# Modulation units from a ring of four buffers, and the attention mask added by VectorE, in a four-layer transformer kernel

## The edit

Late units 9 to 15 now use four buffers: the two slots of `ada_w` and two of the areas, which two depends on the layer's mixer (`late_place`). The loads of a layer are issued as 9 to 12 together and 13 to 15 behind the next weight load (in the last layer 13 and 14, then 15). In the two linear layers the units run as 9 to 12 after projection unit 0 and 13 to 15 after unit 1, where 11 to 14 stood inside unit 1 before. The last layer's places on TensorE stay. In attention the two mask products by the identity, for pairs with 512 keys, are left out, and VectorE adds the mask to both banks in one instruction ahead of the maximum.

```diff
@@ -479,6 +479,15 @@
         early_done = lambda l, u: ADA_UNITS * l + u + 1
         late_done = lambda l, u: ADA_UNITS * l + 2 * ADA_EARLY + u + 1
         early_half = lambda l, u: ada_half(l, u % 2, slice(u // 2 * ADA_N, (u // 2 + 1) * ADA_N))
+        late_areas = lambda l: {"gdn": (2, 3), "gla": (4, 5), "attn": (5, 6)}[KIND[l]]
+
+        def late_place(l, u):
+
+            a, b = late_areas(l)
+            slots = (0, 1) + (None,) * 7 + (0, 1, None, None, 0, 1, None)
+            areas = (None, None) + tuple(range(7)) + (None, None, a, b, None, None, a)
+            return slots[u], areas[u]
+
         late_half = lambda l, u: early_half(l, 2 * ADA_EARLY + u)
 
         block = ctx.enter_context(nc.Block())
@@ -511,9 +520,12 @@
             def load_late(l, *units):
 
                 for u in units:
-                    slot = (u - ADA_RING) % 2
-                    eng.wait_ge(ada_done, late_done(l, u - 2 if u - 2 >= ADA_RING else slot))
-                    eng.dma_start(k4(ada_w[:, slot, :]), late_half(l, u)).then_inc(ada_loaded[slot], 16)
+                    slot, area = late_place(l, u)
+                    eng.wait_ge(ada_done, late_done(l, u - 4 if u - 4 >= ADA_RING else slot if area is None else area + 2))
+                    if area is None:
+                        eng.dma_start(k4(ada_w[:, slot, :]), late_half(l, u)).then_inc(ada_loaded[slot], 16)
+                    else:
+                        eng.dma_start(k4(ada_area[area][:]), late_half(l, u)).then_inc(ada_area_loaded[area], 16)
 
             eng.dma_start(con[:], a["consts"]).then_inc(s_con, 16)
             eng.dma_start(sink[:].rearrange("p a b -> p (a b)"),
@@ -550,7 +562,7 @@
                     for n in range(2 if l == 0 else 0, 6):
                         load(column(a["attn_w_qkv"][slot], n * 256), shared=last(l) and n >= 3)
                         if last(l):
-                            load_late(l, *{1: (9, 10), 2: (11, 12), 3: (13, 14), 4: (15,)}.get(n, ()))
+                            load_late(l, *{1: (9, 10, 11, 12), 2: (13, 14), 3: (15,)}.get(n, ()))
                     wo = a["attn_w_o"][slot]
                 if l == 0:
                     eng.wait_ge(ada_done, sp.next(ada_done, ADA_SLOTS))
@@ -564,19 +576,19 @@
                     w = a["gdn_w_in"][0]
                     for n in PROJ[:2]:
                         load(column(w, n * 256))
-                    load_late(l, 9, 10)
+                    load_late(l, 9, 10, 11, 12)
                     eng.wait_ge(u_ready, sp.next(u_ready, KT))
                     sp.skip(u_ready, -KT)
                     eng.dma_start(tw[:], w[:, 4096:].rearrange("(k p) n -> p k n", p=P)).then_inc(tail_loaded, 16)
                     for p in range(2, 16):
                         load(column(w, PROJ[p] * 256))
-                        load_late(l, *{2: (11, 12), 3: (13, 14, 15)}.get(p, ()))
+                        load_late(l, *{2: (13, 14, 15)}.get(p, ()))
                     wo = a["gdn_w_o"][slot]
                 if KIND[l] == "gla":
                     w = a["gla_w_in"][0]
                     for n in range(2):
                         load(column(w, n * 256))
-                    load_late(l, 9, 10)
+                    load_late(l, 9, 10, 11, 12)
                     eng.wait_ge(w2_zero, sp.next(w2_zero))
                     eng.dma_start(ctw[:], w[:, 3072:].rearrange("(k p) n -> p k n", p=P)).then_inc(tail_loaded, 16)
                     for z in range(2):
@@ -584,7 +596,7 @@
                     eng.dma_start(cw2[32:33, :], a["gla_gate_b"].rearrange("o z d -> o (z d)")).then_inc(w2_loaded, 16)
                     for n in (2, 3, 8, 9, 10, 11, 4, 5, 6, 7):
                         load(column(w, n * 256))
-                        load_late(l, *{2: (11, 12), 3: (13, 14, 15)}.get(n, ()))
+                        load_late(l, *{2: (13, 14, 15)}.get(n, ()))
                     wo = a["gla_w_o"][slot]
                 for n in range(2 if l == 0 else 0, 4):
                     load(column(wo, n * 256), shared=last(l) and n == 3)
@@ -1308,12 +1320,7 @@
                             for m in range(2):
                                 r = 64 * m
                                 mm = eng.matmul(bank[2 * (i % 2) + m][:, c:c + 256], aq[r:r + 64, t, qt * P:(qt + 1) * P],
-                                                akd[r:r + 64, t // 2, c:c + 256], start=True, stop=(qt < 2 or c == 0))
-                        if qt >= 2:
-                            c = 384 if qt == 2 else 256
-                            for m in range(2):
-                                mm = eng.matmul(bank[2 * (i % 2) + m][:, c:c + P], ident, con[:, K_AM + (qt - 2) * P:K_AM + (qt - 1) * P],
-                                                start=False, stop=True)
+                                                akd[r:r + 64, t // 2, c:c + 256], start=True, stop=True)
                         mm.then_inc(score_ready, 1)
                     if i - 3 == len(pairs):
                         eng.wait_ge(pts_ready, pe.next(pts_ready, 2))
@@ -1385,7 +1392,6 @@
             def late_beside(l):
 
                 return {0: u_tile,
-                        1: late_inside(l, {1: (11,), 2: (12,), 4: (13,), 6: (14,)}),
                         2: lambda k: k == 4 and ada_columns(late_bank(l), ADA_LATE)}
 
             def linear_attention(l):
@@ -1396,9 +1402,9 @@
                     column_unit(u_hi, u_lo, (0, 1) if n % 2 == 0 else (2, 3), slice(0, TOK), first=inside.get(n))
                     if n == 0:
                         tail_rows()
-                        ada_late(l, 9, 10)
+                        ada_late(l, 9, 10, 11, 12)
                     if n == 1:
-                        ada_late(l, 15)
+                        ada_late(l, 13, 14, 15)
                     if n == 2:
                         eng.wait_ge(mod_ready, pe.next(mod_ready))
                         eng.wait_ge(low_ready, pe.next(low_ready))
@@ -1703,9 +1709,8 @@
             def ada_late(l, *units):
 
                 for u in units:
-                    slot = u if u < 2 else (u - ADA_RING) % 2
-                    src, loaded = (ada_w[:, slot, :], ada_loaded[slot]) if u < 2 or u >= ADA_RING else \
-                        (ada_area[u - 2], ada_area_loaded[u - 2])
+                    slot, area = late_place(l, u)
+                    src, loaded = (ada_w[:, slot, :], ada_loaded[slot]) if area is None else (ada_area[area], ada_area_loaded[area])
                     ada_rows_unit(u, late_bank(l), src, loaded, 2 * ADA_LATE)
 
             def ada_columns(b, blocks):
@@ -2104,6 +2109,12 @@
                         t, qt = pairs[i]
                         mx, nm, es = (ast[:, k, i % 4, :] for k in (0, 1, 2))
                         eng.wait_ge(score_ready, dve.next(score_ready))
+                        if qt >= 2:
+                            c = 384 if qt == 2 else 256
+                            block = banks[:, 2 * (i % 2):2 * (i % 2) + 2, c:c + P]
+                            mask = con[:, K_AM + (qt - 2) * P:K_AM + (qt - 1) * P].unsqueeze(1).to_broadcast([P, 2, P])
+                            eng.tensor_tensor(block, block, mask, ALU.add).then_inc(dve.own, dve.step())
+                            eng.wait_ge(dve.own, dve.count())
                         eng.tensor_reduce(mx, banks[:, 2 * (i % 2):2 * (i % 2) + 2, 0:keys(qt) * P], AX.X, ALU.max).then_inc(dve.own, dve.step())
                         eng.wait_ge(dve.own, dve.count())
                         eng.scalar_tensor_tensor(nm, mx, -A_SCALE, nsink[:, slot, 2 * t:2 * t + 2], ALU.mult, ALU.min).then_inc(dve.own, dve.step())
```

## The computation

```python
for i in range(DEPTH):                                   # DEPTH = 4
    mod = (s_lat @ ada_w[i] + ada_b[i]).reshape(bsz, 6, 1, d)
    modc = (s_ctx @ ada_w[i] + ada_b[i]).reshape(6, 1, d)
    u = modulate(x, mod[:, 0], mod[:, 1])                # x * (1 + scale) + shift
    uc = modulate(xc, modc[0], modc[1])
    # kind = i % 3: window_attention, gated_deltanet, gla_mixer; i = 3 is attention again
    y, yc = mixer(u, uc, ...)
    x = layer_norm(DN_ALPHA * x + mod[:, 2] * y, ln_g[i, 0], ln_b[i, 0])
    h = modulate(x, mod[:, 3], mod[:, 4])
    x = layer_norm(DN_ALPHA * x + mod[:, 5] * conv_glu(h, ffn_w_up[i], ...), ln_g[i, 1], ln_b[i, 1])
    ...                                                  # the same for xc while i < 3

# window_attention: 16 heads of 64, 4 key heads, queries in blocks of 128, window of 128 to each side
band = (rel >= 0) & (rel <= 2 * A_WINDOW)
s_loc = jnp.where(valid, jnp.einsum('bqkgd,bskd->bkgqs', qb, kb), -jnp.inf)
s_ctx = jnp.einsum('bqkgd,bskd->bkgqs', qb, kc)
p = jax.nn.softmax(jnp.concatenate([s_loc, s_ctx, s_snk], -1), axis=-1)   # s_snk: one sink per head
```

## Baseline

| | |
|---|---|
| measured time, median of 3 | 2705.42 us (2703.98 to 2706.65) |
| the profiled execution: own time, span | 2702.05 us, 2700.0 us |
| PE busy | 2562.9 us, 95% |
| DVE busy | 1186.2 us, 44% |
| ACT busy | 753.0 us, 28% |
| POOL busy | 1596.7 us, 59% |
| granted TensorE clock, mean share of full speed | 0.981 |
| ada_w<-in_ada_w, SyncE's queue | 37 loads of 1024 KB, 5.2 us to landing |

### Its profile

How to read it: one execution, slowest core, us unless ns; L and a number is a source line. 1 busy time by engine, 2 the same in 40 slices (tenths; PEclk the granted TensorE clock), 3 DMA queues, 4 the chain that set the end, 5 groups by cost and what they waited for, 6 DMA issues and landing times. The chain is left out here.

```text
span 2700.0 us, 44874 instructions
## 1 busy us (share of the span) xinstructions
PE 2562.9 (95%) x16465; PEld 2102.0 (78%) x16465; DVE 1186.2 (44%) x2167; ACT 753.0 (28%) x1535; POOL 1596.7 (59%) x1625
## 2 busy tenths in 40 slices
PE   6999999999999799999999989898999999998998
PEld 4767788887588689778888758897788887678997
DVE  2374421223469677541132420486411223565555
ACT  2263311111541444231111223252311111364332
POOL 3544577775458222567777546785577776645663
PEclk9999999999999899999999999999999999999999
DMA  7344333244523100332224542101433245512553
GB/s 253 110 149 164 126 98 104 94 156 157 167 69 94 32 2 2 134 116 94 93 94 156 179 151 78 48 1 52 167 100 102 93 156 171 187 33 86 180 173 107
DMA packets 217167, 305.67 MB, mean 113 GB/s; under 512 B 7331, under 2 KB 155550, under 8 KB 217023
## 3 DMA queue, kind: packets, MB, share of 16 engines
q1 hardware_dynamic: 190095, 250.18, 28.2%
q10 hardware_dynamic: 26928, 53.48, 5.5%
HBM read 302.60 MB, written 1.05 MB: 112 GB/s over the span
## 5 line engine op out<-in xcount | busy, mean ns | idle before, releaser
L639 POOL TENSOR_TENSOR w_lo<-w_raw,w_hi 128x512 fp32r<-128x512 f32 x652 | 858.1, 1316 | 93.6 <-POOL w_hi L636 71.9
L636 POOL TENSOR_SCALAR w_hi<-w_raw 128x512 fp32r<-128x512 f32 x652 | 424.8, 652 | 642.7 <-PE bank L1204 390.8
L1204 PE MATMUL bank<-u_lo,w_hi 128*128 128x512 f32 (+1 forms) x2048 | 761.7, 372 | 7.6 <-DVE u_lo L2034 5.9
L1204 PE MATMUL bank<-u_hi,w_lo 128*128 128x512 f32 (+1 forms) x2048 | 753.6, 368 | 0.0
L1204 PE MATMUL bank<-u_hi,w_hi 128*128 128x512 f32 (+1 forms) x2048 | 752.8, 368 | 0.0
L1204 PEld LDWEIGHTS bank<-u_lo,w_hi 128*128 128x128 f32 x2048 | 389.8, 190 | 97.5 <-issue 26.3
L1204 PEld LDWEIGHTS bank<-u_hi,w_hi 128*128 128x128 f32 x2048 | 389.8, 190 | 63.3
L1204 PEld LDWEIGHTS bank<-u_hi,w_lo 128*128 128x128 f32 x2048 | 389.8, 190 | 60.3
L1917 PE MATMUL bank<-gs_lo,w_hi 128*128 128x512 f32 (+1 forms) x576 | 209.6, 364 | 1.8 <-POOL w_lo L639 1.8
L1917 PE MATMUL bank<-gs_hi,w_lo 128*128 128x512 f32 (+1 forms) x576 | 209.2, 363 | 0.0
L1917 PE MATMUL bank<-gs_hi,w_hi 128*128 128x512 f32 (+1 forms) x576 | 209.1, 363 | 0.0
(11 more groups left out here) (352 smaller groups left out, 3945.5 us busy)
## 6 DMA issues: line engine op xcount, KB each, us to landing
w_raw<-in_ffn_w_up SPq DMA_DIRECT2D x88, 1024.0 KB, 5.1
w_raw<-in_ffn_w_down SPq DMA_DIRECT2D x44, 1024.0 KB, 4.9
ada_area<-in_ada_w ACTq DMA_DIRECT2D x39, 1024.0 KB, 15.1
ada_w<-in_ada_w SPq DMA_DIRECT2D x37, 1024.0 KB, 5.2
w_raw<-in_gdn_w_in SPq DMA_DIRECT2D x16, 1024.0 KB, 5.7
w_raw<-in_attn_w_qkv SPq DMA_DIRECT2D x12, 1024.0 KB, 8.2
ada_w<-in_ada_w ACTq DMA_DIRECT2D x12, 1024.0 KB, 7.4
w_raw<-in_gla_w_in SPq DMA_DIRECT2D x12, 1024.0 KB, 5.4
```

The lines of the kernel that those rows point to most:

```text
L636: eng.tensor_scalar(w_hi[:, q, :], src, 1.0, 0.0, ALU.mult, ALU.add).then_inc(pool.own, pool.step())
L639: eng.tensor_tensor(w_lo[:, q, :], src, w_hi[:, q, :].bitcast(F32), ALU.subtract).then_inc(w_split, 1)
L1204: mm = eng.matmul(bank[banks[m]][:, T], w[:, q, c:c + P], v[:, k, T], start=(k == 0 and n == 0), stop=(k == KT - 1 and n == 2))
```

## On the chip

Faster: a run takes 1.0% less time than it did.

The change took the median from 2706.03 us (2703.98 to 2709.16, 4 runs) to 2678.07 us (2676.59 to 2683.26, 4 runs), a ratio of 0.9899 with a 95% interval of 0.9882 to 0.9916. Measured once more on another occasion it was 2677.91 us against 2703.52 us, 0.9907 (0.9890 to 0.9923).

The account below looks back on a forecast made before the run. The prediction took TensorE to bound the kernel where the change acts. From 2705.4 us it subtracted 11 us for the late units and 6 us for the mask, giving about 2688 us, with a range of 2681 to 2698.

Parts of the forecast that it names:

- the price of the mask: Attention: path to the maximum about 0.2 us shorter for each of 32 masked pairs, 6 us in all.
- The waits for loads go, and nothing takes it back: Late units in the two middle layers: four buffers allow earlier fetches, removing about 8.4 us of TensorE waits.
- the danger named: Rival's part: fetches of units 13 to 15 delay projection weights in the same queue; rival total 2714 us, slower 0.02.
- The late units are worth 11 us: Middle layers: 8.4 us of waits, 1.8 us from units in runs, about 1 us of slow restart.
- I had put 1 us on that: Late units: about 1 us to be saved from TensorE's slow restart behind the waits for loads.
- In the last layer the loads only move, for about nothing: Last layer's late units: their loads are merely moved, with about no effect on time.
- The way by which the change could have lost: Attention rival: VectorE's chain closes the loop, adds cost 0.5 us over 32 pairs, 16 us; total 2714 us, slower 0.02.

## Review

### Why the prediction had the side right and the size too small

The forecast was 2688 us, 17 us less than before, and the change gave 26 to 28. The cause of the gain is shown by doing each part alone: the late modulation units alone took 2683.74 us and the mask alone 2691.18 us, against 2701.76 us for the kernel before. The larger part is the late units, and it is mostly waits for loads that four buffers do away with. The step that failed most is the price of the mask. The forecast took it as the small difference of two latencies on the way to the softmax's maximum, 6 us for 32 pairs; but TensorE's own program set the pace of attention, so that its whole saved work counted, and layer 0's attention alone became 7.5 us shorter.

- **The waits for loads go, and nothing takes it back.** Right. Before, TensorE waited 3.08 and 1.68 us in layer 1 and 3.6 us in layer 2 for units that could be loaded only into a slot just emptied. After, it waits for none of them. The projection weights behind these loads in the same queue, the danger named, were not late either: TensorE had no wait for them in these stretches.
- **The late units are worth 11 us.** Too small. Between the first and the last of these units the kernel took 24.09 and 24.23 us, and with the change 17.49 us each, so 13.3 us. With the four buffers but the units left inside the projection unit it took 18.92 and 18.94 us: the buffers give 10.5 us and the runs 2.9. The forecast had 9.4 and 1.8. In layer 2 the gain by buffers is 5.3 us against 3.6 us of waits: behind the wait of 2.84 us eight instructions took 1.93 us, where they take 1.06 us at full speed, and the granted clock of the stretch was 0.93 against 1.00 in layer 1's. I had put 1 us on that. Why a run saves 1.4 us a layer, where the closer spacing of its units was priced at 0.9, is not shown.
- **In the last layer the loads only move, for about nothing.** Missed. From the layer's late units to its first scores it took 78.59 us before and 75.2 to 75.3 us in every launch with the new loads, but 76.19 and 76.61 us in the two kernels that changed only the mask and kept the old loads. So about 1 us is the loads' (0.59 us of it a wait for the last unit in the trace of before), and some 2.4 us is the clock in the one trace of before: 0.96 of full speed over this stretch, with 0.71 between 2300 and 2305 us and 0.66 between 2366 and 2371 us, against 1.00 with the mask alone changed.
- **The mask is worth 0.2 us a pair, 6 us.** This step failed, in layer 0 most. I priced the path to the maximum, 0.71 us of products against 0.5 us for an add. In layer 0, 16 masked pairs brought 7.5 us, 0.47 a pair. There TensorE's own program sets the pace: it was busy 111.39 of 118.26 us, and 103.26 of 110.73 us after, so its work fell by 8.1 us and the time by 7.5. With no mask at all the stretch took 108.81 us, so the add costs there only 1.0 us (against the change's second launch, at the same granted clock) to 2.3 us. The forecast itself says that TensorE reaches its transposes some 0.5 us sooner, and did not use it.
- **The same price in layer 3: near in size, by luck.** Up to the last scores the change took 2.9 us less, 0.2 a pair, which looks like the forecast. But it is a gain and a loss that the forecast did not have. In the middle of this attention TensorE was busy 33.0 of 33.0 us before, so there too it set the pace: from the fifth to the fifteenth pair one took 3.53 us before and 3.15 us after, 0.38 less. With no mask at all it takes 3.05 us; VectorE, busy 29.7 of 32.0 us after, has come to hold the loop, and the add costs 0.1 us a pair there. At the start, from the first maximum to the fifth, the change took 11.4 us where it was 10.1 before: TensorE waits 2.88 us for the first exponential, where it waited 1.57 us, and its clock is low behind that in each of four traces with the adds (0.92 of full speed up to the last scores in one, 0.96 in another, against 1.00 before). At the end the gain shrinks once more, as TensorE waits 1.93 us for the last probabilities where it waited 0.66 before: 0.5 us of the whole were left in the first trace, with a low clock behind the wait, and 2.7 us in a second launch without it. With no mask this attention took 54.48 us against 60.43 and 58.28 us, most of which is thus the start, the end and the clock. The way by which the change could have lost, VectorE closing the loop, is real, but in one of two attentions and never for more than the products had cost.
- **What is left.** Terms of 13.3, 1, 7.5 and 0.5 to 2.7 us make 22 to 25 us. The parts of the program that no kernel touched differ by 5 us between launches, and that is the size of what remains to 28; a part of it is not the granted clock: between the late units of layer 1 and those of layer 2, two kernels with the same program for TensorE there took 852.1 and 856.3 us at the same mean clock of 0.98. What it is stays open. The range, 2681 to 2698 us, was built around a sum in which three terms were each taken too low: layer 0's attention by 4.3 us, the late units by 2.3 and the last layer's loads by 1.

### What to carry to other kernels

Work that an engine gives up is worth its own time as long as that engine's program sets the pace, and no more once the engine that takes the work over has no wait left; look at the busy share and the waits of both engines in each stretch, its start and end apart from its middle, before pricing a move between them. The latency of one path says little about it: here it gave 0.2 us a pair, where TensorE's pace gave 0.47 in layer 0 and 0.38 in layer 3's loop. A wait for a load into a slot just emptied went here with two more buffers, and the wait is worth more than its length where the clock comes down behind it. Small units are better placed in runs at a seam than singly inside a stream, 1.4 us a layer here.

### What the runs showed of the hardware that I had not expected

- The same wait in the same program can be followed by either clock. Before its next products TensorE stood idle for 1.93 us in one launch of the change and 1.92 us in another; then the same 8 and 32 instructions took 1.77 and 2.91 us in the first and 1.09 and 1.97 us in the second. In the kernel before, an idle time of 3.08 us in layer 1 left the clock at 1.00 and one of 2.84 us in layer 2 did not. In layer 1 of two other launches, the eight instructions behind an idle time of 2.78 us took 1.94 us with only the mask changed, and those behind 2.83 us took 1.07 us with no mask. The Trainium skill, page "TensorE: Matmul & The Clock Gate", section "What's actually happening", says that the clock has two states, 1.2 and 2.4 GHz, and that the point of transition varies from run to run of one kernel; these traces agree.
- Four matmuls of 32 output rows each (eight instructions) cost 0.88 us in a run of such units and 1.06 to 1.07 us alone, and moving four such units out of a stream of 48 projection matmuls, two to the units ahead of it and two to the one behind it, saved 1.4 us a layer.
- An add of 256 elements a lane in place in PSUM, with the mask from SBUF broadcast over two banks, took 0.42 to 0.43 us, no more than a subtraction of that size from PSUM into SBUF. The Trainium skill, page "VectorE: DVE Perf Modes", section "Why PSUM operands drop a tier", says that any PSUM operand caps f32 at the slowest rate; that both instructions read one f32 operand in PSUM and take the same time agrees with it.
